# Softmax probabilities of the cross-attention scaled by their sums' reciprocals on GpSimd instead of VectorE

**Profile.** One profiled execution on the slowest core, in us unless ns is written; L12 is line 12 of the kernel. 1 busy time (PEld: TensorE's weight loads), 2 busy tenths in 40 slices (PEclk: granted clock), 3 DMA queues, 4 the chain that ended last, 5 costly groups with the idle time before them and its releaser, 6 DMA issues.

```text
span 2504.0 us, 43775 instructions
## 1 busy us (share of the span) xinstructions
PE 2380.3 (95%) x13846; PEld 2112.6 (84%) x13846; DVE 1517.6 (61%) x3105; ACT 1273.0 (51%) x2853; POOL 1429.7 (57%) x1771
## 2 busy tenths in 40 slices
PE   7998899999999999999999898999999999899997
PEld 7766777998999999788887687998999999788885
DVE  3244544897754333688886643898663332688885
ACT  4334434455765555455553434455775555455553
POOL 6634036689668887773300145688667887774210
PEclk9998999999999999999999999999999999999999
DMA  5324423244689986899986422243689886899983
GB/s 199 135 76 159 178 85 118 86 160 141 232 296 285 276 252 204 291 341 333 352 312 228 174 96 91 89 157 128 223 282 304 275 261 195 277 343 320 361 319 131
DMA packets 219861, 548.61 MB, mean 219 GB/s; under 512 B 49569, under 2 KB 135585, under 8 KB 194414
## 3 DMA queue, kind: packets, MB, share of 16 engines
q1 hardware_dynamic: 135422, 402.62, 46.9%
q0 software_dynamic: 31536, 117.53, 13.0%
q10 hardware_dynamic: 52800, 27.27, 3.8%
HBM read 478.81 MB, written 68.55 MB: 219 GB/s over the span
## 4 chain that ended last, share of the span: by engine, by line
PE 75%; DVE 13%; POOL 5%; issue 4%; ACT 1%; DMA 1%; POOLq 0%; ACTq 0%; SPq 0%; DVEq 0%
PE psum L1013 25%; PE psum L798 11%; PE psum L799 11%; PE psum L800 11%; PE psum L829 6%; PE psum L834 3%; POOL w_split L684 2%; PE psum L1068 2%; DVE arena L1775 1%; POOL cst L719 1%; DVE arena L1813 1%; PE psum L997 1%; PE psum L1033 1%; DVE arena L1815 1%; DVE arena L1477 1%
## 5 line engine op out<-in xcount | busy, mean ns | idle before, releaser
L684 POOL TENSOR_TENSOR w_split<-w_ring,w_split 128x256 fp32r<-128x256 f32 x1152 | 888.3, 786 | 239.5 <-ACT w_split L1299 183.0
L798 PE MATMUL psum<-uT_split,w_split 128*128 128x320 f32 x2560 | 815.0, 318 | 26.0 <-POOL w_split L684 13.7
L799 PE MATMUL psum<-uT_split,w_split 128*128 128x320 f32 x2560 | 794.9, 311 | 0.0
L800 PE MATMUL psum<-uT_split,w_split 128*128 128x320 f32 x2560 | 794.8, 310 | 0.0
L1299 ACT ACTIVATE w_split<-w_ring 128x256 fp32r<-128x256 f32 x1152 | 472.1, 417 | 476.0 <-PE psum L800 439.5
L798 PEld LDWEIGHTS psum<-uT_split,w_split 128*128 128x128 f32 x2560 | 484.5, 189 | 45.9 <-POOL w_split L684 27.9
L1013 PE MATMUL psum<-v_hl,p_hl 128*128 128x512 f32 x2064 | 487.6, 392 | 14.7 <-DVE p_hl L1926 14.7
L799 PEld LDWEIGHTS psum<-uT_split,w_split 128*128 128x128 f32 x2560 | 485.1, 189 | 0.0
L800 PEld LDWEIGHTS psum<-uT_split,w_split 128*128 128x128 f32 x2560 | 484.3, 189 | 0.0
L1013 PEld LDWEIGHTS psum<-v_hl,p_hl 128*128 128x128 f32 x2064 | 389.9, 189 | 99.2 <-DVE p_hl L1926 16.4
L1920 DVE TENSOR_TENSOR arena<-arena 128x256 f32<-128x256 f32 x256 | 169.3, 697 | 344.5 <-ACT arena L1423 300.8
(11 more groups left out here) (281 smaller groups left out, 2542.4 us busy)
## 6 DMA issues: line engine op xcount, KB each, us to landing
w_ring<-peer_u SPq DMA_DIRECT2D x128, 1024.0 KB, 5.1
w_ring<-peer_v SPq DMA_DIRECT2D x256, 512.0 KB, 5.2
arena<-gates SPq DMA_DIRECT2D x32, 1024.0 KB, 8.2
gates<-w_ring POOLq DMA_DIRECT2D x22, 1024.0 KB, 7.0
weighed<-arena ACTq DMA_DIRECT2D x36, 512.0 KB, 6.8
arena<-weighed SPq DMA_DIRECT2D x36, 512.0 KB, 7.0
w_ring<-w_pq SPq DMA_DIRECT2D x8, 2048.0 KB, 8.5
gates<-arena POOLq DMA_DIRECT2D x10, 1024.0 KB, 8.7
```

The source lines that it names most:

```text
L684: pool.tensor_tensor(split_pair(q, 1), quarter(raw, m, q), split_pair(q, 0).bitcast(F32), ALU.subtract).then_inc(w_lo_ready, 1)
L798: pe.matmul(bank[:, 0:TOK], hi, uT_hi[:, k, :], start=k == 0, stop=False)
L799: pe.matmul(bank[:, 0:TOK], hi, uT_lo[:, k, :], start=False, stop=False)
L800: last = pe.matmul(bank[:, 0:TOK], lo, uT_hi[:, k, :], start=False, stop=k == KD - 1)
```

**Old kernel.**

- time before, median of 3 runs: 2505.77 us (2504.58 to 2507.84)
- the profiled execution's own time: 2505.78 us
- its span: 2504.0 us
- mean granted TensorE clock: 0.978 of full
- TensorE matmul busy: 2380.3 us (95%)
- VectorE busy: 1517.6 us (61%)
- ScalarE busy: 1273.0 us (51%)
- GpSimd busy: 1429.7 us (57%)
- chain that ended last, by engine: PE 75%, DVE 13%, POOL 5%, issue 4%, ACT 1%, DMA 1%

**Computes.**

```python
def cross_attend(u, k, v, w_q, w_o):
    B, T, _ = u.shape
    q = (u @ w_q).reshape(B, T, XATTN_HEADS, XATTN_HEAD_DIM)
    s = jnp.einsum('bthd,bmhd->bhtm', q, k).astype(F32) * (XATTN_HEAD_DIM ** -0.5)
    p = jax.nn.softmax(s, axis=-1).astype(v.dtype)
    o = jnp.einsum('bhtm,bmhd->bthd', p, v).reshape(B, T, D_MODEL)
    return o @ w_o
```

**Modification.** GpSimd does the 12 multiplies of a layer, each when VectorE has signalled the reciprocal of that tile's sum. They stand behind the first group of low parts of `xo`, which moves ahead of the wait for the 12 score tiles and of the load of `keysT`. VectorE keeps the maximum, its scaling and the reciprocal, and no longer waits for a reciprocal of its own to be written. The other seven groups of low parts of `xo` stay behind the load of `keysT`.

```diff
+        sum_inverted = sem("sum_inverted")
...
                 for c in range(2):
                     lower_chunk(f"xq{l}", c)

+                lower_group(pool, f"xo{l}", 0, 0)
+                for j in range(3 * H):
+                    rows = TILES[j % 3][1]
+                    pool.wait_ge(sum_inverted, 12 * l + j + 1)
+                    pool.tensor_scalar(probs[0:rows, j, :], probs[0:rows, j, :], rinv_p[0:rows, j:j + 1], None, ALU.mult
+                                       ).then_inc(p_ready, 1)
                 pool.wait_ge(d_filled, DJ[f"sc{l}"] + 12)
                 pool.dma_start(keysT, t_in["peer_keys"][l]).then_inc(keys_loaded, 16)
-                for c in range(2):
-                    lower_chunk(f"xo{l}", c)
+                lower_chunk(f"xo{l}", 0, 1)
+                lower_chunk(f"xo{l}", 1)
...
                 def normalise(j):
                     rows = TILES[j % 3][1]
                     dve.wait_ge(d_emptied, DJ[f"sc{l}"] + j + 1)
-                    step(dve.reciprocal(rinv_p[0:rows, j:j + 1], rsum[0:rows, j:j + 1]))
-                    dve.tensor_scalar(probs[0:rows, j, :], probs[0:rows, j, :], rinv_p[0:rows, j:j + 1], None, ALU.mult
-                                      ).then_inc(p_ready, 1)
+                    dve.reciprocal(rinv_p[0:rows, j:j + 1], rsum[0:rows, j:j + 1]).then_inc(sum_inverted, 1)
```

**Estimate beforehand.** TensorE was taken to bound the kernel. Closing its wait was to win about 3.2 us a layer, 6.4 us in all, less about 1 us for contention: 2500.4 us, between 2497.5 and 2506.5 us.

**After the run.** Run time stayed within half a per cent, down by 0.49%.

| | before | changed |
|---|---|---|
| median | 2506.28 us (6 runs) | 2494.74 us (6 runs, 2491.95 to 2496.38) |
| ratio, 95% interval | | 0.9951 (0.9938 to 0.9964) |
| span of the profiled execution | 2504.0 us | 2494.6 us |
| mean granted TensorE clock | 0.978 | 0.980 |
| VectorE busy | 1517.6 us | 1507.4 us |

The changed kernel is faster by 0.49%, 11.5 us by the medians.

A forecast was written before the change was run, and what follows sets the result against it.

The forecast's parts named there:

- Where the time lies: TensorE's wait for VectorE's copies of the transposed probabilities, 3.38 us a layer, nearly closes: about 3.2 us a layer, 6.4 in all.
- Why VectorE was late: Before the copies, one VectorE multiply takes 3.00 us, read as held off while GpSimd's four subtractions of 2.76 us use SBUF.
- the clock behind the wait: In the value products behind TensorE's wait: the prediction gave no term, counting only the wait, about 3.2 us a layer.
- The allowance for new contention: In the score stage, GpSimd's SBUF work may hold VectorE's scalings of maxima, 1 to 3 us a layer; about 1 us taken off.
- GpSimd's pace: In the score stage, GpSimd's multiplies, estimated at 0.7 us each, keep pace with the score tiles.
- The prediction's way to a slower kernel: GpSimd's multiply takes twice its subtraction, every maximum's scaling waits: 24 tiles 0.5 us later, about 2511 us; slower by over 0.2%: 0.14.
- Slack behind the stage: Behind the stage nothing has slack, as TensorE is the chain, so the 6.4 us won would reach the end.

**Why the prediction was right in its direction and too small.**

The main cause of the measured gain: before, once a layer, the last but two of VectorE's twelve multiplies of the softmax probabilities was held for 3.00 us while GpSimd did four subtractions of 2.76 us in all. VectorE's copies came late, TensorE waited 3.38 us for them, and behind the wait it ran at the lower clock. Taking the multiplies off VectorE ended both. The time fell from 2506.28 us to 2494.74 us, ratio 0.9951 (0.9938 to 0.9964). With VectorE delayed by 3.06 us of other work at the same place and all else as changed, the time was back at 2508.07 us, against 2507.09 us for the kernel before in the same series, ratio 0.9997 (0.9988 to 1.0007).

- **Where the time lies.** The prediction took TensorE's wait of 3.38 us a layer as the place, and said that the copies would start near 352.2 us instead of 355.38 and close it. They started at 352.04, and the wait fell by 3.33 and 3.32 us. This step held: 6.65 us in the two layers, against the 6.4 forecast.
- **Why VectorE was late.** The prediction read the 3.00 us as a hold by GpSimd's work on SBUF. With those four subtractions moved ahead and all multiplies left on VectorE, the longest multiply took 355 ns, TensorE's wait was 0.73 us, and the time fell to 0.9969 of the kernel before (0.9957 to 0.9982). With the multiplies moved and the subtractions left, it fell to 0.9947 (0.9930 to 0.9963), the changed kernel's time within the intervals. Either move ends the meeting of the two engines; moving the multiplies also ends the last 0.73 us of wait and, in layer 1, the slow stretch behind it (15.86 us from first value product to first output product, against 14.20). The Trainium skill, "SBUF — State Buffer", section "Who interferes with whom", says that a VectorE `tensor_scalar` in a mode with two ports and a GpSimd instruction take one shared pair of ports in turns, the later one fully blocked, and that a VectorE instruction outside those modes with at most one SBUF input is not. The trace agrees on the kinds: the SBUF multiply was held, the PSUM copies took 1.66 us for four beside GpSimd's multiplies and 1.67 without them. By that section whoever issues first keeps the pair for that instruction; here VectorE's record starts 0.08 us before GpSimd's, and yet VectorE was held, through all four. The measurement decides.
- **The step that failed: the clock behind the wait.** The prediction's sum had the wait alone, 3.2 us a layer, and no term for TensorE's pace behind it. In the kernel before, the granted clock was 0.54 over the 5.63 us behind it in layer 0 and 0.52 over 4.63 us in layer 1, mostly 1.2 GHz instead of 2.4; in the changed kernel it was 1.00. The stretch from first value product to first output product took 16.72 and 16.37 us before and 14.20 us in each layer after: 4.69 us that the sum lacked, seven tenths of the wait itself. It could be read ahead of the change: in the trace of the kernel before, 16 value products took 5.34 us right behind the wait and 2.83 us further on. That this is a cost apart from the wait was shown by giving TensorE extra products, whose result nobody reads, to do during the wait: the value products started no earlier in the stage, the clock stayed at 1.00, and the stretch took 14.12 and 14.11 us; the whole time fell to 0.9989 (0.9979 to 0.9998). The Trainium skill, "TensorE: Matmul & The Clock Gate", section "Part 1: The HAM clock gate", describes this: an idle array falls to the lower of two levels, and activity releases it. The traces agree, with 1.00 ahead of the wait, about half behind it, and 1.00 again later.
- **The allowance for new contention.** The prediction took off about 1 us, because a small VectorE scaling of 128x64 took 0.62 us beside GpSimd's subtractions elsewhere. (It put 0.1 to 0.3 us on each of twelve tiles at 1 to 3 us a layer; that is 1.2 to 3.6.) The scalings of a maximum are 128x1 and 64x1, and all 24 took 145 to 154 ns beside GpSimd's multiplies. The example was of another size, and did not carry over, so this 1 us was the second term that was off. Why the 128x1 scalings are not held was not tested.
- **GpSimd's pace.** Estimated at 0.7 us a multiply from its subtractions, it was 0.92 us. That cost nothing: a head of three tiles took TensorE 2.93 us and GpSimd 2.78. The prediction's way to a slower kernel, a GpSimd multiply at twice its subtraction with every scaling waiting for it, needed both; the multiply was 1.3 times the subtraction (0.69 us, from 2.76 for four), and no scaling waited.
- **Slack behind the stage.** The prediction assumed that what is won in the stage reaches the end. That held as far as the times can tell: the medians differ by 11.5 us, the two stages by 11.3. The spans of the two profiled executions differ by 9.4 us, because 2.25 us of the 5.88 won in layer 0 was gone before layer 1's transposes; but the same way took 1111.5 to 1115.2 us in the seven profiled executions, so single traces differ by more than that.

The sum closes: the forecast of 5.4 us faster, 1.0 us for the contention that did not come, 0.25 us more of wait than forecast and 4.7 us of clock make 11.3 us, against 11.5 us measured.

What stays open: when exactly the clock falls. With a wait of 0.73 us in each layer, the stretch behind it stayed at 1.00 in layer 0 and had 0.62 in layer 1. Behind each of the six waits of 2.89 to 3.38 us in the traces there was a slow stretch, and behind none of the six places where the wait was gone or filled. The fall is also not the same size from run to run, so the clock's part in the time is known from the stretches (4.7 us in two layers) better than from the whole (0.9989, 0.9979 to 0.9998, with the wait filled).

**What to carry to other kernels.**

A wait of some 3 us on TensorE, the engine that sets the end here, had a second price in the stretch behind it: compare the granted clock and the time of the same instructions before and after the wait, and put both in the sum. A short VectorE instruction that suddenly takes as long as a run of GpSimd work beside it may be held and not slow, as this one was (3.00 us beside 2.76 us of GpSimd, 0.35 us alone); moving either of the two away cured it, so ask which is the cheaper to move. When sizing such a hold elsewhere, take an example of the same shape: here one of 128x64 misled about one of 128x1.

**What the runs showed of the hardware that was not expected.**

A GpSimd multiply of 128x256 by a column took 0.92 us, and GpSimd's subtraction of two tensors of that size about 0.7 us (2.76 us for four): the form with one tensor was the slower. The same multiply took 0.35 us on VectorE. One VectorE instruction was held through four GpSimd instructions in a row (3.00 us against 2.76), and got no turn between them.
